# Modulation chunks, join scaling and the last attention heads in another order

## The diff under test

- In `columns`, a chunk is turned on TensorE between the two halves of a step's gate and up products, a step after it was computed; VectorE adds one half of a chunk ahead of the step's gated products and the other half behind them, instead of the whole chunk ahead.
- At the joins after the first, ScalarE multiplies the rows by the norm, in two halves of 512 columns a block, into the buffer `xn`; TensorE turns them with plain transposes. GpSimd makes no diagonal there. ScalarE's splits at a join stand in another order around that work.
- The chunks for the heads of the second and third FFN are loaded before the join, and two chunks change places.
- In the attention the last heads' transposes, scores, products and gate rows come in another order.
- At the end of an FFN the gate rows use other banks, and the last chunk of the first FFN is summed later.

The core of the diff, without the ends of the FFNs, ScalarE's side of the attention and bookkeeping:

```diff
@@ -318,8 +318,9 @@
 
         MOD_FIRST = [(0, j) for j in range(4)]
 
-        MOD_HEAD = [(0, 4), (0, 16), (1, 7), None, None]
-        MOD_STEP = [((0, 5), (0, 6)), ((0, 17),), ((1, 14),), ((1, 16),), ()]
+        MOD_HEAD = [(0, 4), (0, 16), (1, 14), None, None]
+
+        MOD_STEP = [((0, 5), (0, 6)), ((0, 17),), ((1, 7),), ((1, 16),), ()]
         MOD_LOOP = [(0, 7), (1, 0), (1, 8), None, None]
 
         MOD_TURN = [None, None, None, (1, 17), None]
...
@@ -498,25 +501,20 @@
 
                 pe.wait_ge(nt_lo, 4 * first + 2 * t + h + 1)
 
-            def columns(kt, first):
+            def columns(between=None):
 
                 o = [None, None]
-                for h in range(kt // 4):
-                    wh, wl = piece()
-                    wh = wh.rearrange("p (k n) -> p k n", k=4)
-                    wl = wl.rearrange("p (k n) -> p k n", k=4)
+                for h in range(2):
+                    wh, wl = views()
                     for t in range(TB):
                         if h == 0:
                             o[t] = bank((A, B)[t])
-                        if first is not None:
-                            turned(t, h, first)
-                        for k in range(4):
-                            kk = 4 * h + k
-                            mm = three(o[t], nth[:, kk, t * P:(t + 1) * P], ntl[:, kk, t * P:(t + 1) * P],
-                                       wh[:, k, :], wl[:, k, :], kk == 0, kk == kt - 1)
-                        if t == 0 and h == kt // 4 - 1:
+                        mm = block_half(o[t], t, h, (wh, wl))
+                        if t == 0 and h == 1:
                             mm.then_inc(filled[A], 1)
                     mm.then_inc(w_used, 1)
+                    if h == 0 and between:
+                        between()
 
             def sums_free(t, s):
                 if s:
...
@@ -645,12 +637,19 @@
             def turn_join(blocks=(0, 1)):
 
                 for t in blocks:
-                    j = n.next("join")
-                    pe.wait_ge(rdiag_ready, j.at + 1)
+                    j = n.next("join").at
+                    if j < TB:
+                        pe.wait_ge(rdiag_ready, j + 1)
                     for h in range(2):
+                        if j >= TB:
+
+                            pe.wait_ge(xs_ready, 2 * (j - TB) + h + 1)
                         for q in range(4):
-                            mm = pe.matmul(ps[:, 2 * t + h, q * P:(q + 1) * P], x[:, t, (4 * h + q) * P:(4 * h + q + 1) * P],
-                                           rdiag[:, t * P:(t + 1) * P], start=True, stop=True)
+                            o, c = ps[:, 2 * t + h, q * P:(q + 1) * P], slice((4 * h + q) * P, (4 * h + q + 1) * P)
+                            if j >= TB:
+                                mm = pe.transpose(o, xnt[:, t, c], ident[:, :])
+                            else:
+                                mm = pe.matmul(o, x[:, t, c], rdiag[:, t * P:(t + 1) * P], start=True, stop=True)
                         mm.then_inc(xt_done, 1)
 
             def turn_half(src, t, h):
...
@@ -748,27 +747,31 @@
 
             def ffn_steps(f):
 
-                def step(par, chunk, early=False):
-                    columns(KT, None)
-                    if early:
-                        turn_chunk()
+                def step(par, between=None, middle=None, behind=None):
+                    columns(between)
                     pe.wait_ge(drained[T], n.seen(T))
-                    down(1 - par)
+                    w = down_piece()
+                    down_block(w, 1 - par, 0, False, False)
+                    if middle:
+                        middle()
+                    down_block(w, 1 - par, 1, False, False).then_inc(w_used, 1)
                     turn_inner()
-                    if chunk:
-                        turn_chunk()
-
-                step(0, MOD_STEP[f], len(MOD_STEP[f]) == 2)
+                    if behind:
+                        behind()
+
+
+                step(0, middle=turn_chunk if len(MOD_STEP[f]) == 2 else None,
+                     behind=turn_chunk if MOD_STEP[f] and not MOD_LOOP[f] else None)
                 c = 2 if MOD_LOOP[f] else 0
                 turns = TURNS - bool(MOD_TURN[f])
                 with pe.Fori(0, turns) as i:
                     n.enter(i, {"piece": 6, A: 2, B: 2, T: 2, **({M: c, "chunk": c} if c else {})})
                     for e in range(2):
-                        step(1 - e, MOD_LOOP[f])
+                        step(1 - e, turn_chunk if MOD_LOOP[f] else None)
                     n.leave(turns)
                 if MOD_TURN[f]:
-                    step(1, True)
-                    step(0, False)
+                    step(1, behind=turn_chunk)
+                    step(0)
 
             def ffn(f, gated):
                 if f == 0:
...
@@ -1001,21 +1002,22 @@
                 scores(5)
                 turn_weights(4)
                 out_half(0, 0, 0)
+                turn_qk(6)
                 mix(4)
-                turn_qk(6)
-                out_half(0, 0, 1)
                 scores(6)
                 turn_weights(5)
-                out_half(1, 0, 0)
+                out_half(0, 0, 1)
+                turn_qk(7)
                 mix(5)
-                turn_qk(7)
-                gate_rows(mod_cols(1, 5))
                 scores(7)
                 turn_weights(6)
-                out_half(1, 0, 1)
+                out_half(1, 0, 0)
                 mix(6)
+                gate_row(mod_cols(1, 5), 0, M)
                 turn_weights(7)
                 mix(7)
+                gate_row(mod_cols(1, 5), 1, T)
+                out_half(1, 0, 1)
                 pe.wait_ge(heads_normed, 16)
                 for t, b in enumerate((A, B)):
                     turn_four(b, t, lambda t, q: qkv[:, t, (4 + q) * P:(5 + q) * P])
...
@@ -1360,13 +1362,28 @@
                                          xnt[:, t, h * BLK:(h + 1) * BLK].rearrange("p (k s) -> p k s", k=4),
                                          ACT.Copy).then_inc(nt_hi, 1)
 
+            def scaled_rows(t, times):
+
+                for _ in range(times):
+                    n.next("norms")
+                act.wait_ge(rstd_done, 2 * TB + n.seen("norms"))
+                for h in range(2):
+                    c = slice(h * BLK, (h + 1) * BLK)
+                    nc.scalar.activation(xnt[:, t, c], x[:, t, c], ACT.Copy, scale=rstd[:, t:t + 1]).then_inc(xs_ready, 1)
+
             def join(g_cols, shift, splits, squared=1, tail=None):
 
                 j = n.next("join").at
                 squares(0)
-                split(splits[0])
+
+                ahead = min(splits[0], 1)
+                split(ahead)
                 if squared == 2:
+                    split(splits[0] - ahead)
                     squares(0)
+                scaled_rows(0, squared)
+                if squared == 1:
+                    split(splits[0] - ahead)
                 if tail is not None:
                     gated_half(1, full_at(B, tail + 1))
                 split(splits[1])
@@ -1379,7 +1396,10 @@
                 split(splits[2])
                 for _ in range(squared):
                     squares(1)
-                split(splits[3])
+                last = min(splits[3], 1)
+                split(splits[3] - last)
+                scaled_rows(1, squared)
+                split(last)
                 return j
 
             def ffn_head(f, j, g_cols, shift):
...
@@ -2016,35 +2038,52 @@
                 c = add_chunk(halves=(0,))
                 split(1)
                 add_chunk(halves=(1,), of=c)
-                split(2)
 
             def ffn_steps(f):
-                if len(MOD_STEP[f]) == 2:
-
-                    keep_turned(chunk_at(*MOD_STEP[f][0]))
+
+                def step(par, kept):
+
+                    split(2)
+                    keep_turned(kept)
+                    split(1)
                     c = add_chunk(halves=(0,))
                     inner()
                     add_chunk(halves=(1,), of=c)
+                    inner_lo(par)
+
+                if len(MOD_STEP[f]) == 2:
+
+                    split(1)
+                    inner()
+                    keep_turned(chunk_at(*MOD_STEP[f][0]))
+                    c = add_chunk(halves=(0,))
+                    split(1)
+                    inner_lo(0)
+                    add_chunk(halves=(1,), of=c)
+                elif MOD_LOOP[f]:
+                    c = add_chunk(halves=(0,))
+                    inner()
+                    add_chunk(halves=(1,), of=c)
+                    inner_lo(0)
                 else:
                     if MOD_STEP[f]:
                         add_chunk()
                     inner()
-                inner_lo(0)
-                if MOD_STEP[f]:
-                    keep_turned(chunk_at(*MOD_STEP[f][-1]))
+                    inner_lo(0)
+                    if MOD_STEP[f]:
+                        keep_turned(chunk_at(*MOD_STEP[f][0]))
```

(80 more changed lines are left out.)

## The program it belongs to

```python
c_act = jax.nn.silu(c)
for i in range(DEPTH):                                   # DEPTH = 2
    mod = (c_act @ mod_w[i] + mod_b[i])[:, None, :]      # 9 vectors of 1024
    sh0, sc0, g0, sh1, sc1, g1, sh2, sc2, g2 = jnp.split(mod, N_MOD, axis=-1)
    h = modulate(rms_norm(x, norm_g[i, 0]), sh0, sc0)    # h * (1 + scale) + shift
    x = x + 0.5 * g0 * swiglu(h, ffn_w_gu[i, 0], ffn_w_down[i, 0])
    h = modulate(rms_norm(x, norm_g[i, 1]), sh1, sc1)
    y = mixer_i(h)                                       # i = 0 pool_mixer, i = 1 diff_attention
    x = x + g1 * y
    h = modulate(rms_norm(x, norm_g[i, 2]), sh2, sc2)
    x = x + 0.5 * g2 * swiglu(h, ffn_w_gu[i, 1], ffn_w_down[i, 1])
x = rms_norm(x, final_g)
h = x                                                    # second block
u = rms_norm_2(h, norm_mix_g)
h = h + second_mixer(u)
u = rms_norm_2(h, norm_ffn_g)
g, up = jnp.split(u @ w_gate_up, 2, axis=-1)
h = h + (jax.nn.silu(g) * up) @ w_down
return rms_norm_2(h, norm_final_g)
```

## Where the time went without the edit

| | before |
|---|---|
| median of three runs | 1445.59 us |
| profiled execution, its own time | 1448.07 us |
| profiled execution, span | 1446.4 us |
| granted TensorE clock, mean | 0.976 |
| TensorE (PE) busy | 1354.8 us, 94% of the span |
| VectorE (DVE) busy | 947.5 us, 66% |
| ScalarE (ACT) busy | 629.4 us, 44% |
| GpSimd (POOL) busy | 168.6 us, 12% |
| DMA, mean over the span | 211 GB/s |

### One profiled run, no edit

One profiled execution on the slowest core, in us unless ns is written; L12 is line 12 of the kernel. 1 busy time (PEld: TensorE's weight loads), 2 busy tenths in 40 slices (PEclk: granted clock), 3 DMA queues, 4 the chain that ended last, 5 costly groups with the idle time before them and its releaser, 6 DMA issues.

```text
span 1446.4 us, 17844 instructions
## 1 busy us (share of the span) xinstructions
PE 1354.8 (94%) x6303; PEld 1104.5 (76%) x6303; DVE 947.5 (66%) x1122; ACT 629.4 (44%) x821; POOL 168.6 (12%) x227
## 2 busy tenths in 40 slices
PE   5989998789999989999999799999899999999997
PEld 2668886668888778888777678888687777888885
DVE  4787886667887678886656456563577556455442
ACT  2433344343433534444566443433554655443341
POOL 2100001210010200001232110000208000000000
PEclk9999999999999999999999899999999999999999
DMA  9998885198885598875532375555346443455540
GB/s 326 322 348 283 305 311 202 42 343 307 295 300 201 184 326 305 303 248 175 169 122 90 99 270 182 174 187 201 110 164 206 150 146 117 161 174 186 201 165 29
DMA packets 179909, 304.81 MB, mean 211 GB/s; under 512 B 8516, under 2 KB 122580, under 8 KB 179592
## 3 DMA queue, kind: packets, MB, share of 16 engines
q1 hardware_dynamic: 159272, 224.62, 46.5%
q0 software_dynamic: 20576, 79.37, 15.1%
HBM read 302.91 MB, written 1.05 MB: 210 GB/s over the span
## 4 chain that ended last, share of the span: by engine, by line
PE 43%; DVE 2%; ACT 2%; POOL 1%; issue 1%; DMA 1%; SPq 0%; POOLq 0%; DVEq 0%; ACTq 0%
PE ps L493 13%; PE ps L495 12%; PE ps L494 12%; PE ps L652 1%; DVE wlo L1836 1%; PE ps L918 1%; PE ps L938 1%; ACT whi L1268 1%; PE ps L585 0%; DMA raw<-in_w_gate_up 0%; DMA raw<-in_ffn_w_gu 0%; DVE xres L2105 0%; DVE xn L2102 0%; ACT ps L1341 0%; PE ps L927 0%
## 5 line engine op out<-in xcount | busy, mean ns | idle before, releaser
L1836 DVE TENSOR_TENSOR wlo<-raw,whi 128x2048 fp32r<-128x2048 f32 x212 | 479.9, 2296 | 71.5 <-ACT whi L1268 69.1
L493 PE MATMUL ps<-whi,nthi 128*128 128x512 f32 (+1 forms) x1264 | 508.3, 402 | 7.6 <-DVE ntlo L2140 5.8
L495 PE MATMUL ps<-whi,ntlo 128*128 128x512 f32 (+1 forms) x1264 | 496.2, 393 | 0.0
L494 PE MATMUL ps<-wlo,nthi 128*128 128x512 f32 (+1 forms) x1264 | 495.8, 392 | 0.0
L1268 ACT ACTIVATE whi<-raw 128x2048 fp32r<-128x2048 f32 x212 | 397.4, 1910 | 97.0 <-DMA raw<-in_ffn_w_gu 35.0
L493 PEld LDWEIGHTS ps<-whi,nthi 128*128 128x128 f32 x1264 | 241.8, 191 | 57.0 <-issue 5.4
L495 PEld LDWEIGHTS ps<-whi,ntlo 128*128 128x128 f32 x1264 | 240.4, 190 | 51.3
L494 PEld LDWEIGHTS ps<-wlo,nthi 128*128 128x128 f32 x1264 | 241.4, 191 | 46.3
L1877 DVE SCALAR_TENSOR_TENSOR arena<-arena,cact 128x512 f32<-128x512 f32 x238 | 178.9, 752 | 12.3 <-DMA arena<-in_mod_w 3.8
L493 PE MATMUL ps<-whi,hthi 128*128 128x512 f32 x440 | 173.9, 395 | 4.7 <-DVE htlo L1927 4.7
L495 PE MATMUL ps<-whi,htlo 128*128 128x512 f32 x440 | 172.4, 392 | 0.0
(11 more groups left out here) (253 smaller groups left out, 897.0 us busy)
## 6 DMA issues: line engine op xcount, KB each, us to landing
raw<-in_ffn_w_gu SPq DMA_DIRECT2D x176, 512.0 KB, 5.1
arena<-in_mod_w POOLq DMA_DIRECT2D x72, 1024.0 KB, 7.6
raw<-in_ffn_w_down SPq DMA_DIRECT2D x88, 512.0 KB, 6.0
raw<-in_w_in SPq DMA_DIRECT2D x44, 512.0 KB, 4.7
raw<-in_w_gate_up SPq DMA_DIRECT2D x44, 512.0 KB, 4.9
raw<-in_diff_w_qkv SPq DMA_DIRECT2D x24, 512.0 KB, 4.6
raw<-in_w_down SPq DMA_DIRECT2D x22, 512.0 KB, 5.9
raw<-in_diff_w_o SPq DMA_DIRECT2D x8, 512.0 KB, 4.2
```

The costliest lines, as they stand in the source:

```text
L493: pe.matmul(o, hi, wh, start=start, stop=False)
L494: pe.matmul(o, hi, wl, start=False, stop=False)
L495: return pe.matmul(o, lo, wh, start=False, stop=stop)
L1836: v.tensor_tensor(wlo[:, s * PIECE:(s + 1) * PIECE], raw[:, r * PIECE:(r + 1) * PIECE], hi, ALU.subtract).then_inc(w_lo, 1)
```

## Forecast, written ahead of the run

The prediction took TensorE to bound the kernel and summed 6 + 1 + 3 + 1.5 + 0.5 = 12 us, less 1 us for later splits: 1445.6 - 11 = 1434.6 us. It predicted 1435 us, range 1424 to 1445.

## Measured

Change in run time: -2.3%.

The change takes 1411.45 us (median of 4 runs, 1409.41 to 1414.11) against 1445.95 us for the kernel before in the same comparison: a ratio of 0.9774, 95% interval 0.9755 to 0.9792, or about 34.5 us less.

A forecast was written before the change was run, and what follows sets the result against it.

The forecast's parts named there:

- the chunk halves: In the FFN steps, halves on both sides of the products start these some 3 us sooner; 3 us of TensorE's 6.0 us wait goes.
- The premise that only TensorE work that goes, or one of its waits, can move the end: Whole kernel: TensorE, busy for 1354.8 of 1446.4 us, bounds it, so nothing else can shorten it.
- The joins' scaling: At the joins, plain transposes in twelve row blocks take 10.8 us off TensorE's work; 6 us counted, plus 1 us of waits.
- The wait for the diagonal: At the joins, TensorE waits 18.2 us in seven times; ScalarE's 1.16 us replaces GpSimd's 0.61 us, for 1 us of gain.
- Sooner loads: Loading chunks sooner was counted as a gain of 0.5 us.
- The attention's order: In the last heads, an output product goes ahead of the 2.7 us wait for normalized heads: 1.5 us after small new waits.
- Adding the terms: Whole kernel: gains of 6, 1, 3, 1.5 and 0.5 us sum to 12 us, less 1 us for later splits.
- The way to slower: At six joins ScalarE's half rows delay splits and gated halves by 14 us, giving 1454 us; slower by over 0.5%: chance 0.10.

## Looking back

### Why the prediction was wrong

The main cause of the gain of 34.5 us is that VectorE's chunk work no longer stands ahead of the products that TensorE waits for. With that part alone the kernel took 1434.4 us, 10.6 us less than before; with everything else of the change but that part it took 1429.2 us, so inside the change it is worth about 18 us (some 5 us either way), half of the whole. That part also moves the first FFN's last chunk and gate rows, which were not run apart. The other half is the joins' scaling, about 7.5 us, ScalarE's order and the sooner loads in the heads of the second and third FFN, where the trace of the change is 6.9 and 2.6 us ahead, and the attention's order, about 1.7 us.

- **The step that failed: the chunk halves, counted at 3 us.** The prediction took half of the 6.0 us that the full turns of a step waited for the products. Measured: 10.6 us alone and about 18 us inside the change. The term was too small for three reasons. The wait went as a whole, and others with it: with the chunks' part alone the full turns' wait fell from 6.0 us to none, that of the half turns at heads and ends from 12.6 to 10.8 us, that for the chunk itself from 4.0 to 2.4 us, 9.4 us together. A stop of TensorE also cost clock: in the first FFN's first step of the kernel before, waits of 2.5 and 2.0 us grew the gap between two neighbouring high by high products, 0.68 us as a rule, to 7.1 us (two turns included), and the next 8 us held 31 matmuls where 41 go at the full clock. With the chunks' part alone TensorE's busy time fell by 3.1 us with no matmul less. And the same place would have grown into a larger wait as soon as anything ahead of it got faster: with only ScalarE's order in the heads changed, 7.0 us were gained in the second FFN's head and 5.7 us lost in its steps, where TensorE waited 4.57 us for products behind a whole chunk.
- **The premise that only TensorE work that goes, or one of its waits, can move the end** left out the clock. Of the 37.7 us between the two spans 18.8 are idle time and 10.7 the transposes' work; the other 8.2 us of busy time went with the time at half clock, 70.3 us before and 43.7 us after.
- **The joins' scaling, counted at 6 us of the 10.8 us of TensorE work that goes, and 1 us of waits.** The work did go: with this part alone TensorE's busy time fell by 9.1 us. But that kernel took 1442.3 us, 2.7 us less than before with an interval that touches nothing. Its trace was 8.4 us ahead at the end of the second FFN's head and lost 6.9 us in the second FFN's steps and the third FFN's head, where TensorE waited longer behind a whole chunk and behind a late gated half, and the clock fell. Inside the change the part is worth about 7.5 us, some 5 us either way. So 7 us was right in size only in the company of the other parts, and the prediction had no such condition: that it came near is in part luck.
- **The wait for the diagonal.** The prediction saw GpSimd's 0.61 us replaced by ScalarE's 1.2 us and expected little. It had the duration of an undisturbed join. At the join to the second FFN the diagonal took 3.28 us beside a split of VectorE, and that join gained 5.3 us. Over the kernel TensorE's wait at the joins went from 18.2 us for the diagonal to 13.1 us for ScalarE's rows. The Trainium skill has a rule for this: in "SBUF — State Buffer", section "SBUF: two separate sides", VectorE, in an operation with two operands in SBUF, and GpSimd share a pair of ports, which the one that starts first keeps for its whole instruction. The trace agrees: when the diagonal started, at 273.60 us, VectorE was in an addition of two operands in SBUF (273.06 to 274.28) and went straight on to the split, which has two as well, and the diagonal ended 0.39 us after the split.
- **Sooner loads, counted at 0.5 us.** Alone they gave 7.3 us (1437.7 us). The prediction gave no reason for its size. The chunk for the head had held up the weights of that head, these a split, and behind that split stood the gated half: with the loads alone the split started at 314.26 us instead of 318.26 us before. What they are worth inside the change was not measured.
- **ScalarE's order in the heads, not counted.** Two moved lines in ScalarE's FFN head, which put the last gated half ahead of both splits, have no term in the prediction. Alone they gave 3.1 us (1441.8 us), and 7.0 us at the place itself.
- **The attention's order, counted at 1.5 us.** The 2.7 us wait for the normalized heads is gone, and TensorE's idle time over the last heads fell by 1.7 us, as forecast; the order was not run by itself.
- **Adding the terms.** The four parts that ran alone give 2.7 + 10.6 + 3.1 + 7.3 = 23.7 us; the change gives 34.5 us. The prediction summed each part as if the next wait behind it stayed the same size. For the chunks' part the runs show that it does not.
- **The way to slower**, ScalarE's extra rows holding up splits and gated halves, did not show. With the joins' scaling alone the late gated halves of the second and third FFN's heads stood behind splits that waited 5.49 and 4.60 us for their weights, while ScalarE was idle.

### What to carry to other kernels

Price a wait of the pacing engine by the whole gap around it, until its instructions run at their usual pace again, not by the microseconds that the list of waits gives; here a stop also cost clock. When several engines work through fixed lists, look one stage further for what the pacing engine meets once it arrives sooner: a side job ahead of the work that it waits for, harmless while it is late, gives back what was gained. Parts that take away successive waits can be worth more together than alone (here the chunk halves: about 18 us inside the change, 10.6 us alone), and parts that take away the same wait (late weights, and the order behind them) less.

### What the runs showed of the hardware

GpSimd's small operations stretch beside VectorE's splits by more than their own length. Of the fourteen diagonals in the trace of before, five met a split; they took 2.15 to 3.28 us, and each ended 0.4 to 0.5 us after that split. The other nine took 0.61 to 0.73 us. At the second block of the join to the second FFN, three splits run from 283.92 to 290.61 us, and three GpSimd operations beside them took 1.95, 2.49 and 2.15 us where the same ones took 0.19, 0.55 and 0.61 us elsewhere:

```profile
284.31 1.95 POOL L2711 TENSOR_SCALAR ss<-ss 128x1 f32<-128x1 f32 x1 [7.43 <-ACT ps L1341]
286.34 2.49 POOL L2714 TENSOR_TENSOR rstd<-ss,power 128x1 f32<-128x1 f32 x1
288.94 2.15 POOL L2718 TENSOR_SCALAR rdiag<-ident,rstd 128x128 f32<-128x128 f32 x1
```

A norm of one value per row thus waits for a split of 2048 columns, each in turn; the change removes the third of these waits and keeps the first two (1.93 and 2.48 us after). And TensorE's time at half the granted clock fell from 70.3 to 43.7 us when its stops got fewer and shorter, 17 us of it in the first 340 us of each span.
